# One third of the expert weight loads issued from ScalarE's queue instead of SyncE's

## The edit

In each expert stage, the tiles that go where a gate tile of the same stage lay (28 of the 96 tiles of a stage, listed in `T_ACT`) are no longer loaded by SyncE. ScalarE issues them, on its own queue, in its program behind the silu of the expert whose gate tiles lay there. All other loads stay with SyncE, in the order as before. The last tile of a stage, which is loaded in two halves, stays with SyncE too.

```diff
+    T_ACT = [[n for n in range(base, base + E * TPE - 1)
+              if TILE_BEFORE[n] is not None and TILE_BEFORE[n] >= base and (TILE_BEFORE[n] - base) % TPE < 2]
+             for base in T_MOE]
+
+    def expert_rows(layer, n):
+
+        e, c = divmod(n - T_MOE[layer], TPE)
+        w = t[("moe_w_gate", "moe_w_up", "moe_w_down")[c // 2]][layer]
+        return w.rearrange("e (p r k) n -> e r p (k n)", p=P, k=4)[e, c % 2]
...
         def experts(layer):
 
-            ws = [t[w][layer].rearrange("e (p r k) n -> e r p (k n)", p=P, k=4)
-                  for w in ("moe_w_gate", "moe_w_up", "moe_w_down")]
             for i in range(E * TPE):
-                e, c = divmod(i, TPE)
-                n, src = T_MOE[layer] + i, ws[c // 2][e, c % 2]
+                n = T_MOE[layer] + i
+                src = expert_rows(layer, n)
+                if n in T_ACT[layer]:
+                    continue
                 if n in T_ONCE:
...
                 act.wait_ge(tile_used, base + TPE * e + 2)
                 act.wait_ge(hid_done, n + 1)
                 f(silu_g, PS[2][:, 0:S], ACT.Silu).then_inc(silu_done, 1)
+                for later in T_ACT[layer]:
+                    if TILE_BEFORE[later] - base in (TPE * e, TPE * e + 1):
+                        act.dma_start(slot(later), expert_rows(layer, later)).then_inc(landed[SLOT_OF[later]], 16)
                 act.wait_ge(turned, n + 2)
```

## The program it belongs to

```python
def ec_moe(x, w_router, w_gate, w_up, w_down):
    cap = CAPACITY_FACTOR * N // N_EXPERTS            # 32 tokens for each of 16 experts
    aff = softmax(x @ w_router)
    gates, idx = top_k(swapaxes(aff, 1, 2), cap)
    xin = x[bidx, idx]
    h = silu(xin @ w_gate[e]) * (xin @ w_up[e])       # each of w_gate, w_up, w_down is 1024x1024 for each expert
    out = (h @ w_down[e]) * gates
    return zeros_like(x).at[bidx, idx].add(out)
```

## The kernel as it stood

| | before |
|---|---|
| time, median of 3 (lowest to highest) | 1522.17 us (1520.83 to 1522.42) |
| the profiled execution | 1518.65 us, span 1516.7 us |
| busy: TensorE (PE), VectorE, ScalarE, GpSimd | 83%, 34%, 15%, 21% |
| moved by DMA | 498.89 MB, 329 GB/s over the span |
| chain that ended last, by engine | PE 44%, DMA 41%, DVE 5% |
| largest parts of that chain | `in_moe_w_down` loads 25%, PE L921 13%, `in_moe_w_gate` loads 6% |

### Profiler output for the unedited kernel

One profiled execution on the slowest core, in us unless ns is written; L12 is line 12 of the kernel. 1 busy time (PEld: TensorE's weight loads), 2 busy tenths in 40 slices (PEclk: granted clock), 3 DMA queues, 4 the chain that ended last, 5 costly groups with the idle time before them and its releaser, 6 DMA issues.

```text
span 1516.7 us, 21574 instructions
## 1 busy us (share of the span) xinstructions
PE 1257.0 (83%) x9317; PEld 727.2 (48%) x9317; DVE 519.9 (34%) x970; ACT 224.0 (15%) x469; POOL 313.1 (21%) x266
## 2 busy tenths in 40 slices
PE   8998987558667668999897667677768999999998
PEld 7554433224223224865543223223324975899943
DVE  2577210001001006676510000000002555489894
ACT  1132100000000001351200000000000144212120
POOL 1525000000000004684200000000000644375700
PEclk9999999888888999999999888878889999999999
DMA  9938899999999999845699999999999973835100
GB/s 348 374 125 345 328 428 427 428 427 427 427 428 426 428 426 369 335 167 194 261 427 427 428 427 427 427 426 428 427 428 406 341 236 114 266 124 190 61 1 28
DMA packets 88286, 498.89 MB, mean 329 GB/s; under 512 B 8452, under 2 KB 31392, under 8 KB 63872
## 3 DMA queue, kind: packets, MB, share of 16 engines
q1 hardware_dynamic: 85728, 490.23, 79.7%
q0 software_dynamic: 2464, 7.29, 1.4%
HBM read 496.42 MB, written 1.07 MB: 328 GB/s over the span
## 4 chain that ended last, share of the span: by engine, by line
PE 44%; DMA 41%; DVE 5%; another core or an unknown queue 1%; issue 1%; ACT 1%; SPq 0%; DVEq 0%
DMA weight_ring<-in_moe_w_down 25%; PE bank L921 13%; DMA weight_ring<-in_moe_w_gate 6%; PE bank L924 6%; DMA weight_ring<-in_moe_w_up 6%; PE bank L1217 5%; PE bank L1412 4%; PE bank L1269 3%; DMA phase_room<-in_moe_w_gate 3%; PE bank L1282 3%; PE bank L883 2%; PE bank L1192 1%; PE bank L1381 1%; PE bank L1136 1%
## 5 line engine op out<-in xcount | busy, mean ns | idle before, releaser
L1217 PE MATMUL bank<-weight_ring,x_tok 128*32 128x256 f32 x3328 | 221.4, 414 | 115.0 <-DMA weight_ring<-in_moe_w_up 96.3
L1217 PEld LDWEIGHTS bank<-weight_ring,x_tok 128*32 128x32 f32 x3328 | 109.5, 116 | 221.7 <-issue 82.5
L1269 PE MATMUL bank<-weight_ring,xT 128*32 128x512 f32 x864 | 140.2, 781 | 75.7 <-DMA weight_ring<-in_moe_w_down 70.2
L723 POOL TENSOR_TENSOR weight_ring<-weight_ring 128x512 f32<-128x512 f32 x120 | 164.8, 1404 | 174.8 <-PE bank L921 73.3
L714 POOL TENSOR_TENSOR weight_ring<-weight_ring 128x512 f32<-128x512 f32 x60 | 81.3, 1386 | 464.5 <-DMA weight_ring<-in_w_qkv 443.3
L2205 DVE TENSOR_TENSOR xT<-xT,bank 128x256 f32<-128x256 f32 x32 | 13.5, 421 | 455.1 <-PE bank L1217 455.1
L1282 PE MATMUL bank<-x_tok,xT 128*128 128x512 f32 x256 | 122.5, 622 | 0.0
L2210 DVE COPY x_tok<-bank 128x512 f32<-128x512 f32 x32 | 22.1, 692 | 256.9 <-PE bank L1269 256.9
L1269 PEld LDWEIGHTS bank<-weight_ring,xT 128*32 128x32 f32 x864 | 27.6, 127 | 158.6 <-DMA weight_ring<-in_moe_w_down 72.0
L751 POOL DMA_DIRECT2D phase_room<-in_gla_w_in x1 | 0.9, 944 | 433.9 <-PE bank L1269 433.9
L1282 PEld LDWEIGHTS bank<-x_tok,xT 128*128 128x128 f32 x256 | 48.1, 198 | 85.6 <-issue 85.6
(11 more groups left out here) (303 smaller groups left out, 1519.8 us busy)
## 6 DMA issues: line engine op xcount, KB each, us to landing
weight_ring<-in_moe_w_gate SPq DMA_DIRECT2D x52, 2048.0 KB, 49.9
weight_ring<-in_moe_w_up SPq DMA_DIRECT2D x52, 2048.0 KB, 49.5
weight_ring<-in_moe_w_down SPq DMA_DIRECT2D x52, 2048.0 KB, 49.2
phase_room<-in_moe_w_gate SPq DMA_DIRECT2D x12, 2048.0 KB, 48.5
phase_room<-in_moe_w_up SPq DMA_DIRECT2D x12, 2048.0 KB, 49.9
weight_ring<-in_w_up SPq DMA_DIRECT2D x22, 1024.0 KB, 10.7
phase_room<-in_moe_w_down SPq DMA_DIRECT2D x8, 2048.0 KB, 50.1
weight_ring<-in_gla_w_in SPq DMA_DIRECT2D x6, 2048.0 KB, 23.7
```

The costliest lines, as they stand in the source:

```text
L723: nc.gpsimd.tensor_tensor(b, a, b, ALU.subtract).then_inc(weights_summed[x], 1)
L1217: last = mm(bank[q * CAP:(q + 1) * CAP, 0:S], xinT[:, 4 * r + k, j * CAP:(j + 1) * CAP], w[k][:, q * S:(q + 1) * S], start=(r == 0 and k = ...
L1269: last = mm(PS[i][k * CAP:(k + 1) * CAP, :], hidT[:, 4 * r + k, :], w[k][:, i * 512:(i + 1) * 512], start=(r == 0), stop=(r == 1), skip_gr ...
```

## Forecast, written ahead of the run

The prediction took the DMA engines, at 427 GB/s, to bound the expert stages. Late restarts of 4.3 + 4.2 = 8.5 us on 1522.2 led to a forecast of 1530.0 us, between 1520 and 1535, slower with 0.66.

## On the chip

The kernel now needs 0.59% more time.

| | before | after |
|---|---|---|
| median | 1521.76 us (1520.83 to 1522.42) | 1529.76 us (1528.85 to 1530.22) |
| after to before | | 1.0059, 95% interval 1.0047 to 1.0072 |

The changed kernel is 8 to 9 us slower, and the forecast was 1530.0 us. The profile shows the forecast cause at the start of each expert stage, and another one, which was not forecast, at its end.

The account below looks back on a forecast made before the run.

Parts of the forecast that it names:

- the late restart of the DMA engines: Start of each expert stage: the first refill, put behind ScalarE's silu, restarts the DMA engines later, 4.3 + 4.2 = 8.5 us.
- in which order two queues are served, should not matter: Mid-stage: who issues a load and the queue order change nothing, as the same bytes pass engines without gaps.
- ScalarE's issuing cost nothing: Mid-stage: ScalarE is busy some 6 of 100 us, so issuing loads there costs nothing on the path.
- the forecast's rival, 1% more bandwidth: Both expert stages: two queues close small gaps, giving back 8 us, for 1522 us; within 0.2% had 0.22, faster 0.12.

## Review

### Why the prediction was right in its sum, and wrong in two steps

The forecast was 1530.0 us, and the changed kernel took 1529.8. That the sum fits so well is luck, because two errors cancel: the term that was forecast is smaller than forecast, and a second one was ruled out that exists.

**Main cause: the late restart of the DMA engines, as forecast.** At the start of each expert stage all places are full and the DMA engines are idle (busy 0.06 of the last microsecond before the first refill); the refill of the first place starts them again. The change moves this refill from the moment at which TensorE has used the first gate tile to ScalarE's silu, 3.85 us later, and the stage has no spare bandwidth afterwards (427 GB/s with the engines busy all the time). Three runs show it. With these two loads alone on ScalarE the kernel was slower by a factor of 1.0041, 6.2 us, and its two expert stages together were 5.9 us longer. With all loads on SyncE's one queue and the first refill held back by as much, it was slower by 1.0039, 5.9 us, and its stages were 5.7 us longer. With the two loads put back on SyncE and the other 26 of a stage left on ScalarE, the ratio fell from 1.0059 to 1.0020.

**First wrong step: the term's size.** The forecast counted 4.3 and 4.2 us of idle engines (its rows give 4.23 and 4.24), 8.5 in all; added to 1522.2 us this is 1530.7, and the forecast was put at 1530.0. The term measured about 6 us. It took the end of the silu for the issue, where the trace has the loads going out at its start, 3.85 us after the gate tile was used. And it counted idle time instead of missing bytes: in the kernel before, the first 15 us from that use run at 363 GB/s and not at 427, partly because it drops to 246 to 377 GB/s from 6 to 10 us after it, which the changed kernel does not do behind its later start. After the change the same 15 us run at 280 GB/s. The difference is 1245 KB, 2.9 us at 427 GB/s, and 3.1 us in the second stage.

**Second wrong step: "in which order two queues are served, should not matter".** That holds in mid-stage and fails at the end of a stage. Loads on the second queue land after 15 to 24 us instead of 49 (medians), and the down tiles that stay on SyncE's queue after 51.0 instead of 49.2. At the end the first down tile of the second expert from last comes late, while two later tiles are there already. From it on TensorE waits for no tile and needs 27.3 to 29.0 us of its own work, during which the remaining tiles land: in the second stage it came to the last half tile 3.2 us after that had landed. In the kernel before it kept pace with the landings and used that half tile within 0.1 us. With the first two refills on SyncE, so that no late restart is left, this costs a factor of 1.0020 (1.0010 to 1.0029), 3.0 us, and with them on ScalarE but early 1.0023, 3.5 us. With the last 13 tiles of each stage on SyncE as well, and 22 loads of each stage still on ScalarE, it is gone: 1.0003 (0.9994 to 1.0013), and the two stages together are 0.2 us longer than before. So mid-stage disorder cost nothing that could be measured, although the longest wait for an up tile rose from 3.1 to 7.8 us.

**What was right.** ScalarE's issuing cost nothing: with 22 loads of each stage on it the time was that of before, within 2.0 us by the interval. And the second queue gave no bandwidth: 427 GB/s in mid-stage with one queue and with two, so the forecast's rival, 1% more bandwidth, fell.

**What stays open.** By the lengths of the stages, one execution of each kernel, the two losses add up within 1.0 us a stage; a smaller overlap is not settled. Why the kernel before runs slowly 6 to 10 us after its start is not shown. TensorE's 27.3 to 29.0 us at the end include matmuls that only keep the engine busy (four groups of 2.0 us); whether the end loss shrinks without them was not tried.

### What to carry to other kernels

Where the DMA engines set the time, look for the moments when they run dry: the load that starts them again must hang on nothing but the freed place, and its lateness costs the bytes that the engines would have moved, not its delay. A second queue for part of a stream gives no bandwidth and lets that part overtake; in the middle of a saturated stream this cost nothing here, but in the last dozen tiles it bunches the consumer's work behind a late tile, so let the last tiles of a stream arrive in the order of use. A forecast that hits the total can still be wrong in its parts, and only runs that undo one part at a time show it; where a part is a few microseconds, the length of the stage in the trace shows it more sharply than the time of the whole.

### What the runs showed of the hardware

A 2 MB load that shares the DMA engines with a deep queue lands in 15 to 24 us (medians) from a second queue that gets two loads at a time, against 46 to 51 us from the first, with the sum of both at the 427 GB/s of one queue.

TensorE's granted clock at one place decides 1.7 us. In two executions of the changed kernel, four stages in all, the down products of expert 14 took 5.34 us in two and 3.64 us in two. In one execution these windows over the products of both stages show it (PEclk is the third number from the end):

```profile
556.67:562.00 5.33, 5.33 (x33) 1.62 (x33) 0.00 (x0) 0.60 (x1) 0.00 (x0) 0.68 0.98 418
...
1150.20:1153.80 3.60, 3.60 (x33) 1.13 (x33) 0.00 (x0) 0.60 (x1) 0.00 (x0) 1.00 1.00 428
```

A mean of 0.68 lies between the two levels, 1.2 and 2.4 GHz; in the other stage the full level was granted throughout. Ahead of both TensorE had idled, 2.52 and 2.70 us, for the down tile. In the kernel before, such a slow stretch hides in the wait for the next tile: at 1138.00 us the products with expert 14's second down tile took 3.37 us instead of 1.92, and TensorE still waited 0.93 us for the next gate tile. Where TensorE's own work sets the end of the stage, it adds 1.7 us. That a run of the changed kernel has it in the first stage, in the second or in both may explain part of the spread of its times; no run isolates this.
